# Gated-attention outputs for two heads at once, placed between the halves of projection pieces, with the first memory scores inside the last piece

### What does this kernel compute?

```python
def gla_chunked(q, k, v, log_a):            # chunks of 64 tokens, 4 heads, key width 64, value width 128
    ...
    att = jnp.where(causal, jnp.einsum('nbhck,nbhsk->nbhcs', q_dec, k_dec), 0.0)
    o_intra = jnp.einsum('nbhcs,nbhsv->nbhcv', att, vc)
    def step(S, inp):
        qd, kt, vv, bl = inp
        o_inter = jnp.einsum('bhck,bhkv->bhcv', qd, S)
        S = jnp.exp(bl)[..., None] * S + jnp.einsum('bhck,bhcv->bhkv', kt, vv)
        return S, o_inter
    ...
    o = (o_intra + o_inter)...

def gla_mixer(...):
    ...
    o = rmsnorm(o, out_norm)
    return o * jax.nn.silu(g), mq, S

def mem_attend(mq, mk, mv):                 # 4 heads of width 128, 256 memory tokens
    s = jnp.einsum('blhd,bmhd->bhlm', mq, mk) * (MEM_HEAD_DIM ** -0.5)
    p = jax.nn.softmax(s, axis=-1)
    return jnp.einsum('bhlm,bmhd->blhd', p, mv)
```

### What does the change do?

The outputs leave the list of steps between pieces and become a function of a pair of heads and of some tiles; two tiles are done after the first half of piece 9 (10) and two after the whole piece. In a tile the products of the two heads alternate, so that one on rows 0 to 63 is followed by one on rows 64 to 127. Memory scores of head 0, and the sum of squares of gated head 0, move between the halves of piece 11; the banks of even and odd memory heads are exchanged. ScalarE squares heads 0 and 1 earlier, and takes the exponentials of memory head 0 and the norm of gated head 0 ahead of the eviction of piece 11. VectorE takes maximum 0 first and gates head 0 earlier, and the sample's softmax comes behind the exponentials of head 1. GpSimd's four gate products are spread over three quarters.

```diff
+        def mem_bank(h):
+            return 2 * ((h + 1) % 2)
...
-                def outputs(h):
-                    j, r = h // 2, 64 * (h % 2)
-                    pe.wait_ge(att_ok, h + 1)
-                    if h >= 2:
-                        pe.wait_ge(o_out, h - 1)
-                    b = 2 + h % 2
-                    for t in range(TT):
-                        last = mm(PS[:, b, P * t:P * t + P], vT[:, t, P * h:P * h + P], att[:, h, t, :], start=True, stop=False)
-                        for n in (2 * t, 2 * t + 1):
-                            if n:
-                                last = mm(PS[:, b, CH * n:CH * n + CH], S[r:r + 64, n - 1, j, :],
-                                          zT[r:r + 64, j, CH * n:CH * n + CH], start=False, stop=(n == 2 * t + 1))
-                    last.then_inc(o_done, 1)
...
-                elif n == 5:
-                    pe.wait_ge(st_ok, 1)
-                    outputs(0)
-                    outputs(1)
-                elif n == 6:
-                    outputs(2)
-                    outputs(3)
+            def outputs(j, ts_):
+                pe.wait_ge(st_ok, 1)
+                pe.wait_ge(att_ok, 2 * j + 2)
+                for t in ts_:
+                    for h in (2 * j, 2 * j + 1):
+                        b = 2 + h % 2
+                        if t == 0 and j:
+                            pe.wait_ge(o_out, h - 1)
+                        last = mm(PS[:, b, P * t:P * t + P], vT[:, t, P * h:P * h + P], att[:, h, t, :], start=True, stop=False)
+                    for n in (2 * t, 2 * t + 1):
+                        for h in (2 * j, 2 * j + 1):
+                            r = 64 * (h % 2)
+                            if n:
+                                last = mm(PS[:, 2 + h % 2, CH * n:CH * n + CH], S[r:r + 64, n - 1, j, :],
+                                          zT[r:r + 64, j, CH * n:CH * n + CH], start=False, stop=(n == 2 * t + 1))
+                            if n == NCH - 1:
+                                last.then_inc(o_done, 1)
...
+                def within_piece(i):
+                    after_piece(i - 1)
+                    if i == 9:
+                        outputs(0, (0, 1))
+                    if i == 10:
+                        outputs(1, (0, 1))
+                    if i == 11:
+                        pe.wait_ge(o_out, 4)
+                        mem_scores(0)
+                        norm_sums(("gla", 0), [GN[0]], 1, cuts(PROMPT))
...
-                    fm_piece(4 * (IN0 + IN0 + 2 + i // 2) + 2 * (i % 2), in_banks(i), (hh, hl), midway=lambda: after_piece(i - 1))
+                    fm_piece(4 * (IN0 + IN0 + 2 + i // 2) + 2 * (i % 2), in_banks(i), (hh, hl), midway=lambda: within_piece(i))
                     if 6 <= i < 10:
                         norm_sums(("mq", 0, i - 6), [B6], 1, cuts(PROMPT))
                     gla_step(i - 4)
+                    if i == 9:
+                        outputs(0, (2, 3))
+                    if i == 10:
+                        outputs(1, (2, 3))
+            def mem_scores(h):
+                pe.wait_ge(mq_ok, h + 1)
+                if h >= 2:
+                    pe.wait_ge(pe_ok, h - 1)
+                for t in range(TT):
+                    last = mm(PS[:, mem_bank(h) + t // 2, 256 * (t % 2):256 * (t % 2) + 256],
+                              zT[:, 8 + h, P * t:P * t + P], memKT[:, h, :], start=True, stop=True)
+                last.then_inc(sc_done, 1)
...
             def mem_prompt():
-                pe.wait_ge(o_out, 4)
                 pe.wait_ge(dense_free[0], 9)
-                def scores(h):
-                    ...
...
-                scores(0)
-                scores(1)
+                mem_scores(1)
                 next(sample_steps)
-                gla_norm(0)
                 gla_norm(1)
-                scores(2)
+                mem_scores(2)
                 pe.wait_ge(pairc_free, 4)
                 transposes(0)
                 transposes(1)
-                scores(3)
+                mem_scores(3)
...
+            def exponentials(h):
+                act.wait_ge(mx_ok, h + 1)
+                tables(LNEXP)
+                if h >= 2:
+                    B7.get(act, ("pT", h - 2, 1))
+                for t in range(TT):
+                    last = fn(pb0[h % 2][:, t, :], PS[:, mem_bank(h) + t // 2, 256 * (t % 2):256 * (t % 2) + 256], ACT.Exp,
+                              scale=MSC, bias=s_mx(h % 2)[:, t:t + 1], accum_out=s_sum(h % 2)[:, t:t + 1])
+                last.then_inc(pe_ok, 1)
...
                     if 8 <= i < 12 or 16 <= i:
                         ii = i - 8 if i < 12 else i - 12
                         m = ii if ii < 4 else (ii + 4 if ii < 8 else ii - 4)
+                        if ii == 11:
+                            exponentials(0)
+                            gla_norm(0)
                         piece_out(i + 8)
                         for c, b in enumerate(in_banks(ii)):
                             last = copy(zT[:, m, HALF * c:HALF * c + HALF], PS[:, b, 0:HALF])
...
                     if 20 <= i < 23:
                         gate_sigmoid(i - 20)
+                    if i == 22:
+                        first_gla[0] = pl.sq
+                        gla_square(0)
+                        gla_square(1)
...
+                exponentials(1)
                 sample_softmax(0)
-                gla_square(0)
-                gla_square(1)
                 gate_sigmoid(3)
-                exponentials(0)
-                exponentials(1)
                 act.wait_ge(mq_ok, 4)
-                gla_norm(0)
+                gla_norm(1)
                 probabilities_out(0)
                 exponentials(2)
                 probabilities_out(1)
-                gla_norm(1)
                 gla_square(2)
                 gla_square(3)
                 memory_high(0)
...
                 def maximum(h):
                     dve.wait_ge(sc_done, h + 1)
                     m = s_mx(h % 2)
-                    link(v.tensor_reduce(m, PS[:, 2 * (h % 2):2 * (h % 2) + 2, :].rearrange("p a (b m) -> p (a b) m", b=2), AX.X, ALU.max))
+                    link(v.tensor_reduce(m, PS[:, mem_bank(h):mem_bank(h) + 2, :].rearrange("p a (b m) -> p (a b) m", b=2), AX.X, ALU.max))
                     ts(m, m, -MSC, None, ALU.mult).then_inc(mx_ok, 1)
...
+                maximum(0)
                 sample_max(0)
+                maximum(1)
+                normalise(0)
                 sample_normalise(0)
-                maximum(0)
-                maximum(1)
+                gated(0)
                 sample_probs(0)
-                normalise(0)
                 normalise(1)
                 maximum(2)
                 probabilities_out(0)
-                gated(0)
                 probabilities_out(1)
                 normalise(2)
                 maximum(3)
...
                 h = n - FIRST_QUARTER[g]
                 if not on_vector(n):
                     low_part(n)
-                if n == FIRST_QUARTER[IN0 + OUT0] + 3:
-                    for a in range(4):
-                        pool.wait_ge(sig_ok, a + 1)
-                        gp.tensor_tensor(zT[:, 4 + a, :], zT[:, 4 + a, :], sig[a], ALU.mult).then_inc(eg_ok, 1)
+                for a in {1: (0, 1), 2: (2,), 3: (3,)}.get(n - FIRST_QUARTER[IN0 + OUT0], ()):
+                    pool.wait_ge(sig_ok, a + 1)
+                    gp.tensor_tensor(zT[:, 4 + a, :], zT[:, 4 + a, :], sig[a], ALU.mult).then_inc(eg_ok, 1)
```

More of the change, by code:

```diff
@@ L1423, in first_pieces, with gla_square, gla_norm @@
                     small_rstd("ms0", rstd[:, 1, SEQ:TOK], D)
+            first_gla = [0]
+            def gla_square(h):
+                act.wait_ge(o_out, h + 1)
+                square(raw_o[:, h], SEQ)
+            def gla_norm(h):
+                act.wait_ge(sq_used, first_gla[0] + h + 1)
+                fn(gla_rstd[h], PS[:, GN[h].b, :], ACT.Ln, scale=1.0 / GDV, bias=eps[:, 0:1]).then_inc(GN[h].free, 1)
+                GN[h].read(act, ("norm", "gla", h))
+                fn(gla_rstd[h], gla_rstd[h], ACT.Exp, scale=-0.5).then_inc(rstd_ok, 1)
+                pl.norm += 1
+            def exponentials(h):
[7 more added lines that the diff above has]
+                last.then_inc(pe_ok, 1)
             def mix_gla():
@@ L1511, in mem_prompt @@
             def mem_prompt():
[L1512 to L1534, removed]
                 def token_high(h):
```

### What did one profiled run look like?

One profiled execution on the slowest core, in us unless ns is written; L12 is line 12 of the kernel. 1 busy time (PEld: TensorE's weight loads), 2 busy tenths in 40 slices (PEclk: granted clock), 3 DMA queues, 4 the chain that ended last, 5 costly groups with the idle time before them and its releaser, 6 DMA issues.

```text
span 944.0 us, 15083 instructions; the slowest of 8 cores (936.4 to 944.0 us)
## 1 busy us (share of the span) xinstructions
PE 896.6 (95%) x6443; PEld 746.5 (79%) x6443; DVE 338.3 (36%) x584; ACT 347.1 (37%) x644; POOL 331.9 (35%) x281
## 2 busy tenths in 40 slices
PE   4988999999899899999999999999999998889998
PEld 3867868888599799999999999999996876333332
DVE  4585033112843542221122221122472778213330
ACT  4754234343833444432234432344452343111110
POOL 3857334322234254444444444444460112100000
PEclk9999999977999899999999999999999999989999
DMA  9865311120113222222232222222345955999994
GB/s 280 240 182 180 130 44 45 57 90 1 45 38 95 92 90 90 90 90 91 90 90 90 90 90 90 90 79 68 111 149 178 313 180 189 321 315 317 308 314 132
DMA packets 85681, 131.53 MB, mean 139 GB/s; under 512 B 4818, under 2 KB 54123, under 8 KB 83292
## 3 DMA queue, kind: packets, MB, share of 16 engines
q1 hardware_dynamic: 82784, 113.58, 38.7%
q0 software_dynamic: 2832, 17.00, 5.3%
HBM read 126.56 MB, written 4.03 MB: 138 GB/s over the span
## 4 chain that ended last, share of the span: by engine, by line
PE 87%; DVE 8%; ACT 3%; issue 1%; DMA 0%; SPq 0%; POOL 0%; DVEq 0%; ACTq 0%
PE PS L561 54%; PE PS L955 8%; PE PS L598 7%; PE PS L964 4%; PE PS L585 3%; PE PS L518 2%; DVE scr L1820 1%; PE PS L766 1%; DVE xT L2198 1%; DVE prod L2197 1%; PE PS L1147 1%; PE PS L763 1%; PE PS L882 1%; PE PS L527 1%; PE PS L818 1%
## 5 line engine op out<-in xcount | busy, mean ns | idle before, releaser
L2437 POOL TENSOR_TENSOR parts_r<-wring,parts_r 128x512 fp32r<-128x512 f32 (+1 forms) x220 | 294.8, 1345 | 386.4 <-ACT parts_r L1317 385.7
L561 PE MATMUL PS<-hh_r,parts_r 128*128 128x258 f32 x2048 | 381.3, 286 | 1.2 <-ACT E L1317 1.2
L561 PEld LDWEIGHTS PS<-hh_r,parts_r 128*128 128x128 f32 x2048 | 323.1, 192 | 4.9 <-ACT E L1317 1.7
L561 PE MATMUL PS<-hl_r,parts_r 128*128 128x258 f32 x1024 | 272.0, 286 | 0.0
L1317 ACT ACTIVATE parts_r<-wring 128x512 fp32r<-128x512 f32 (+1 forms) x232 | 142.6, 623 | 334.7 <-PE PS L561 296.9
L561 PEld LDWEIGHTS PS<-hl_r,parts_r 128*128 128x128 f32 x1024 | 196.3, 192 | 0.1
L561 PE MATMUL PS<-E_r,parts_r 128*128 128x258 f32 x1056 | 129.2, 283 | 0.0
L561 PEld LDWEIGHTS PS<-E_r,parts_r 128*128 128x128 f32 x1056 | 127.8, 189 | 0.1
L2114 DVE TENSOR_TENSOR xT<-xT,PS 128x516 f32<-128x516 f32 x32 | 22.2, 693 | 115.1 <-PE PS L561 115.1
L598 PE MATMUL PS<-parts_r,E_r 128*128 128x512 f32 x160 | 49.5, 428 | 8.8 <-POOL parts_r L2437 6.0
L2158 DVE SCALAR_TENSOR_TENSOR scr<-scr,cv 128x512 f32<-128x512 f32 x22 | 16.7, 761 | 101.9 <-ACT scr L1604 101.9
(11 more groups left out here) (422 smaller groups left out, 1043.5 us busy)
## 6 DMA issues: line engine op xcount, KB each, us to landing
wring<-w_ffn_up SPq DMA_DIRECT2D x26, 1024.0 KB, 6.7
wring<-w_ffn_down SPq DMA_DIRECT2D x12, 1024.0 KB, 6.4
wring<-w_mem_kv SPq DMA_DIRECT2D x8, 1024.0 KB, 9.8
wring<-w_in_gla SPq DMA_DIRECT2D x8, 1024.0 KB, 5.7
wring<-w_out SPq DMA_DIRECT2D x8, 1024.0 KB, 7.3
wring<-w_in_sb SPq DMA_DIRECT2D x7, 1024.0 KB, 7.6
E<-w_ffn_up SPq DMA_DIRECT2D x6, 1024.0 KB, 17.0
wring<-w_ffn_down SPq DMA_DIRECT2D x4, 768.0 KB, 5.6
```

The lines of the kernel that those rows point to most:

```text
L561: last = mm(PS[:, banks[c], 0:w], part(n, a, 512)[:, P * k:P * k + P], x[:, kk, o:o + w], start=(q == 0 and k == 0 and a == 0 and x is src ...
L2437: gp.tensor_tensor(part_as(n, 1, src, w), src, part_as(n, 0, src, w), ALU.subtract).then_inc(wlo_ok, 1)
```

### How fast was the old version?

| | |
|---|---|
| time, median of 3 runs | 947.46 us (944.54 to 948.28) |
| the profiled execution's own time | 945.87 us |
| its span (slowest core, number 6) | 944.0 us (the cores: 936.4 to 944.0) |
| TensorE busy | 896.6 us, 95% of the span |
| VectorE, ScalarE, GpSimd busy | 338.3, 347.1, 331.9 us |
| chain that ended last | TensorE 87%, VectorE 8%, ScalarE 3% |
| mean granted TensorE clock of the cores | 0.972 (core 6) to 0.984 |

### What did the forecast say?

TensorE was taken to bound this stretch, working without a gap. The sum was 947.5 - 9.7 - 4 + 4 = 937.8, rounded to 938.5 us for possible remaining half clock, with a range of 932 to 945.

### Faster or slower?

Run time went down by 0.57%.

The kernel after takes 940.36 us (median of 5 runs), against 945.92 us before (5 runs): a ratio of 0.9943, interval 0.992 to 0.9965. So it is faster by about 5.4 us, inside the predicted range of 932 to 945 and short of the predicted 938.5.

The account below looks back on a forecast made before the run.

Parts of the forecast that it names:

- Full clock through the outputs: Outputs of heads 0 to 3: 9.9 and 9.5 us ran at 0.50 clock; full clock would bring back about 9.7 us.
- Why the clock stays: Outputs: two shorter runs of small matmuls with half a projection piece between should mostly end the clock's fall; no row showed it.
- Overlap of the two heads: Outputs: half-row products of two heads overlap on alternate row halves, 16 us becoming an estimated 12 us, 4 us saved.
- Memory stage: Memory scores around the last piece: TensorE idle time grows by 3 us, half clock costs 1 us more, 4 us lost.
- Head 1's maximum: Memory stage: the sample's probabilities now wait behind this step, whose scaling alone takes 1.30 us.
- The rest of the kernel: Everything outside the outputs and the memory stage: the prediction's sum gave it no term.

### Why was the prediction right in direction and too large in size?

The main cause of the gain is the new order of the output products, two heads on alternate row halves; the moved memory scores take a good part of it back. In the stage from the last state updates to the output projection, on the median core, the outputs gave 13.8 us (74.37 to 60.54) and the memory scores took 5.6 (60.54 to 66.09). With the new outputs alone the kernel took 935.59 us (0.9879 of before), with the whole change 940.36 us (0.9943).

The forecast was 9 us faster, measured were 5.4. In the stage it summed to 9.7 us, and 9.0 on the slowest core and 8.3 on the median core came of it; that is near in part by luck, as the overlap gave some 1.6 us more than was counted and the memory stage took 1.6 us more.

**Full clock through the outputs, 9.7 us: confirmed for the slowest core, less on the others.** The prediction took the slowest core's 19.4 us at half clock, and all of it went: after the change every core has clock 1.00 from the first output to the last. Over the eight cores 13.7 to 20.5 us had been at half clock there, median 17.1. Two cores of the kernel before show the price: with 13.7 us at half clock in the outputs the stage took 71.2 us, with 20.5 it took 74.5, and both had 3.4 us of half clock in the memory stage. At that price, 3.2 us for 6.8, the median core got about 8 us back, an estimate.

**Why the clock stays: half of the reason.** The prediction put it down to cutting each run of small matmuls in two, with half a projection piece between, and counted the alternate row halves for their overlap only. With the split, but one head after the other, the half clock in the outputs was mostly gone, as forecast, but not wholly on any core: 3.4 us on five cores and 6.8 on three. With the heads alternating and the runs left whole behind their pieces, the clock stayed at 1.00 on all cores and the stage took 60.4 us, as with both (60.5). These whole runs lasted 4.5 us, those of the split without alternation 3.4 to 3.8 us at full clock, so a short run is not what decides. Alternation suffices, and the split brings the stage nothing beside it.

**Overlap of the two heads, 4 us: mis-sized, it was about 5.6.** Eight half-row records take 0.59 us where four took 0.58, as assumed, but the full-row products of two heads also became cheaper, 0.45 to 0.71 us a pair against 0.84. All outputs now take 8.9 us (2.31 + 2.27 + 2.05 + 2.26 in the chain), not the 12 that were counted. The 16 us to start from were too many as well: the first chunk of each head has no state before it and so no half-row product, and one head after the other at full clock the outputs take about 14.4 us (runs of 3.37 and 3.82 us on a core of the kernel with the split alone, each counted twice). That is 5.5 us saved. With the split but without alternation the stage took 67.9 us, 7.4 us more, 1.7 of it clock: 5.7 us by that count.

**Memory stage, 4 us lost: right in kind, mis-sized, and by another path.** It lost 5.6 us (the stage with the new outputs alone against the whole change). TensorE's idle time in the stage grew by 3.9 us (4.7 to 8.6 on the median core) where the prediction had 3; the other 1.7 us, where it had 1, go with more half clock in the stage (3.4 us with the outputs alone, 10.2 with the whole change). TensorE waits 5.4 us for the sample's softmax, which the change puts behind the exponentials of two heads on ScalarE, where its longest wait had been 2.5 us. Head 1's maximum, which the prediction had in this path as well, with 1.30 us for its scaling, is not in it: the scaling took 0.17 us and ended at 227.13 us, 1 us before ScalarE came to that head's exponentials. With the softmax ahead and another head's scores in the wait the stage fell to 62.3 us and the time to 0.988 of before.

**The rest of the kernel, put at nothing: this did not hold for the slowest core.** The stage gained 8.3 us on the median core, the time 5.6 us between the two profiled executions. In these the slowest core started the stage 0.9 us later (190.3 against 189.4), gained 9.0 us in it (74.5 to 65.5), and then took 682.6 us to the end where the slowest before took 680.1 us: 0.9 - 9.0 + 2.5 = -5.6. The 2.5 us go with half clock in the second layer. By windows (before, core 6, the slowest; then after, core 0, the slowest, and core 6, the fastest):

```profile
720.00:850.00 130.00, 118.41 (x754) 0.93 0.76 248
...
720.00:850.00 130.00, 118.77 (x738) 0.91 0.79 257
...
720.00:850.00 130.00, 118.38 (x794) 0.97 0.85 279
```

The instructions there are the same. In every profiled kernel some cores lose more clock there than others, and the slowest sets the time: before, core 6 alone needed 680.1 us for this part and the other seven 675.5 to 676.3; after, three cores needed 680.1 to 682.6 us. An earlier arrival is not needed for that: with the moved memory scores alone the stage ended some 4 us later than before, and five cores needed 680.0 to 683.2 us. What decides which cores lose the clock there stays open.

### What carries over to other kernels?

Where TensorE has products on half of its rows, let two independent ones on opposite halves alternate in the program: here it halved the time of the half-row products (eight records in 0.59 us, four before in 0.58) and also kept the clock, and it needed no other place in the schedule (60.4 us for the stage where they stood, 60.5 in the new places, 74.4 before). Before moving work of one stage into another, look at which small chain is served behind it: here a sample's softmax of 0.45 us, put behind the exponentials of two heads (1.8 us each) and a norm, left TensorE idle for 5.4 us, and the half clock behind the wait raised the price. Judge the parts of a change one by one: the whole was faster (940.36 us), and better without its second half (935.59 us).

### What did the runs show of the hardware?

The granted clock fell to half in a stretch in which TensorE was busy without any gap in the records: before, 4.80 us busy of 4.80 at 1.00, then 9.90 of 9.90 at 0.51. In the first of these and into the second it did products on one row half alternating with single full-row products; with the same products on alternate row halves the clock stayed at full in every core. The Trainium skill (TensorE: Matmul & The Clock Gate, What's actually happening) says that the clock follows how busy TensorE has been; that agrees with the half clock behind the 5.4 us wait, while a busy record alone was not enough to hold the clock in the outputs.

The cores of one execution lose the clock in different places: after the change the fastest core (931.8 us) had the clock at 0.97 between 720 and 850 us and the slowest (938.4 us) at 0.91, with the same program.
